# Seven block products for two more gate and up tiles, with the token factors made in the order of their use

## The diff under test

`PLAIN`, the number of tiles that are not made by seven block products, goes from 4 to 2 in both stages. `by_halves` and its helpers go; each stage has 6 whole weight units instead of 10 and two more chunks of weights for seven products. The token factors are made in the order of use: all four quadrants and two differences before the up result of tile 1 is scaled, two differences and all seven low parts in the down product of tiles 0 and 1. That down product now goes over all four pairs of banks. The buffers of `tok` and the ring of split weight parts have new places.

```diff
-PLAIN, SEVEN, NQ = 4, 7, 4
+PLAIN, SEVEN, NQ = 2, 7, 4
-FFN_UNITS = 10
+FFN_UNITS = 6
+def first_pair(m):
+    return (2, 3, 0, 1, 2, 3, 2, 3)[m]
...
 # VectorE
+            def first_tokens(f):
+                quadrant(f, 4, 0, 1)
+                tokens_sum(f, 1, 4, 0, 8)
+            def other_tokens(f):
+                quadrant(f, 3, 1, 1)
+                quadrant(f, 5, 1, 0)
+                tokens_sum(f, 4, 3, 4, 13)
             def ffn(f, finish=None):
-                u = U_HALVES[f]
-                quadrant(f, 2, 0, 1)
+                tokens_sum(f, 2, 3, 1, 13)
                 add_tile(f, 0, 0)
+                tokens_lo(f, 0)
+                tokens_sum(f, 6, 5, 2, 19)
                 add_tile(f, 0, 1)
-                quadrant(f, 3, 1, 1, 0, 2)
+                tokens_lo(f, 1)
                 add_tile(f, 0, 2)
-                quadrant(f, 3, 1, 1, 2, 4)
+                tokens_lo(f, 2)
+                part_lo(f, 0)
                 add_tile(f, 0, 3)
-                tokens_lo(f, 2)
-                add_tile(f, 0, 4)
                 tokens_lo(f, 3)
-                for m in range(5, DT):
-                    add_tile(f, 0, m)
-                split_lo(u + 3)
-                split_lo(u + 4)
-                tokens_again(f, 4, 1)
...
-                tokens_lo(f, 4)
-                tokens_lo(f, 5)
+                part_lo(f, 1)
+                for i in range(4, SEVEN):
+                    add_tile(f, 0, i)
+                    tokens_lo(f, i)
+                add_tile(f, 0, DT - 1)
...
 # VectorE, first stage
             proj_final(3)
-            tokens_lo(0, 0)
+            first_tokens(0)
+            split_lo(9)
             dve.wait_ge(unit_done, U_MEM[3] + 1)
-            quadrant(0, 1, 0, 0)
-            split_lo(9)
-            tokens_lo(0, 1)
+            other_tokens(0)
             ffn_up(0, U_FIRST[1][1], 1)
...
 # VectorE, second stage
             split_lo(U_FFN2 + 4)
-            tokens_lo(1, 0)
+            first_tokens(1)
             ffn_gate(1, U_FFN2 + 2, 1)
             split_lo(U_FFN2 + 5)
-            quadrant(1, 1, 0, 0)
-            tokens_lo(1, 1)
+            other_tokens(1)
             ffn_up(1, U_FFN2 + 3, 1)
...
 # TensorE, down_plain
                 for m in range(2, DT):
-                    pe.wait_ge(down_added, ADD_COUNT * f + m - 1)
+                    if m == 2:
+                        pe.wait_ge(gate_scaled, GT * (f + 1))
+                    elif m == 3:
+                        pe.wait_ge(up_scaled, PLAIN * (f + 1))
+                    else:
+                        pe.wait_ge(down_added, begin + (1, 2, 5, 6)[m - 4])
...
 # TensorE, ffn
-                by_halves(f, 0, u, 0)
                 down_plain(f)
-                by_halves(f, 0, u, 1).then_inc(unit_done, 1)
...
-                by_halves(f, 1, u + 5, 1).then_inc(unit_done, 1)
                 for n in range(NPART):
```

More of the change, by code:

```diff
@@ L63 @@
 UNITS = U_FFN2 + FFN_UNITS
-U_HALVES = (U_SB - 6, UNITS - 6)
+U_END = (U_SB, UNITS)
 CHUNKS = TILES7 + NGRP - 1
 def w_slot(k):
-    return (k + (k >= U_HALVES[0] + 3) + (k >= U_SB) + (k >= U_HALVES[1] + 3)) % NW
+    return k % NW
 def w_free(k):
-    for u in U_HALVES:
-        if u + 3 <= k < u + 6:
-            return u + 2 if k < u + 5 else u + 3
     return k - NW + 1
@@ L96 @@
     CHUNK += [("tile", _t)]
-    if _t % 2 == 1:
+    if _t % 2 == 1 and _t > 3:
         CHUNK += [("pair", (_t - 3) // 2)]
@@ L382, in layer @@
         mT = at("mT", AR + 24 * K, [P, DT, MEM])
-        oh = at("oh", AR + 56 * K, [33, TOE])
+        oh = at("oh", AR + 72 * K, [33, TOE])
         mT_hi = at("mT_hi", AR + 16 * K, [P, DT, MEM], F32R)
@@ L386, in layer @@
         rel = at("rel", sm + 224, [33, 6])
-        toe = at("toe", AR + 62 * K, [2, TOE])
+        toe = at("toe", AR + 78 * K, [2, TOE])
         EXT = AR + 72 * K
@@ L403, in layer @@
         b_sum_lo = [at(f"b_sum_lo{i}", EXT + 6 * K + 2 * K * i, [P, 512], F32R) for i in range(3)]
-        TOK_HI = (AR + 40 * K, AR + 32 * K, HL + 16 * K, HH, AR + 56 * K, AR + 64 * K, HL + 16 * K, HL + 24 * K)
-        TOK_LO = (AR + 48 * K, AR + 24 * K, HL + 24 * K, HH + 8 * K, HH + 16 * K, HL, HH + 24 * K, HL + 8 * K)
-        TOK_FULL = (AR + 48 * K, AR + 24 * K, HH + 24 * K, HL, HH + 16 * K, HL, HH + 24 * K, HL + 8 * K)
+        TOK_HI = (HL, HL + 8 * K, HH + 16 * K, HL + 16 * K, HL + 24 * K, HH + 24 * K, AR + 64 * K)
+        TOK_FULL = (AR + 40 * K, AR + 56 * K, HH, AR + 24 * K, AR + 48 * K, AR + 32 * K, HH + 8 * K)
         tok_hi = [at(f"tok_hi{i}", o, [P, 4, 512], F32R) for i, o in enumerate(TOK_HI)]
-        tok_lo = [at(f"tok_lo{i}", o, [P, 4, 512], F32R) for i, o in enumerate(TOK_LO)]
+        tok_lo = [at(f"tok_lo{i}", o, [P, 4, 512], F32R) for i, o in enumerate(TOK_FULL)]
         tok = [at(f"tok{i}", o, [P, 4, 512]) for i, o in enumerate(TOK_FULL)]
-        raw2 = [at("raw2_0", RAW, [P, 2, 1024]), at("raw2_1", WH + 4 * K, [P, 2, 1024])]
-        RING = (WH, WL, WL + 4 * K, WL + 8 * K)
+        raw2 = [at("raw2_0", RAW, [P, 2, 1024]), at("raw2_1", WH + 8 * K, [P, 2, 1024])]
+        RING = (WH + 4 * K, WL + 4 * K, WH, WL + 8 * K)
         q_hi = [at(f"q_hi{i}", o, [P, 512], F32R) for i, o in enumerate(RING)]
@@ L596, in after_slot @@
             else:
-                eng.wait_ge(unit_done, U_HALVES[f] + (4, 4, 5, 6)[n])
+                eng.wait_ge(unit_done, U_END[f] - (GT if n < 2 else 0))
         def after_chunk(eng, f, c, *halves):
@@ L742, in chunks @@
                         if c == 0:
-                            sp.wait_ge(split_done, U_HALVES[f] + 6)
+                            sp.wait_ge(split_done, U_END[f] - 1 + half)
                         elif c == 1:
-                            sp.wait_ge(unit_done, U_HALVES[f] + 6)
+                            sp.wait_ge(unit_done, U_END[f])
                         else:
@@ L889, in split_hi @@
                 act.wait_ge(raw_in[k % NRAW], 16 * (k // NRAW + 1 + (CHUNKS // 2 if k >= U_SB else 0)))
-                if k in (U_SB, U_SB + 1):
+                if k == U_SB:
+                    act.wait_ge(part_done, NPART - 2)
+                elif k == U_SB + 1:
                     act.wait_ge(part_split, NPART)
@@ L928, in tokens_hi @@
             def tokens_hi(f, i):
[L930 to L937, removed]
-                nc.scalar.activation(tok_hi[i][:], tok[i][:], ACT.Copy).then_inc(tok_hi_done, 1)
[L940 to L945, removed]
+                act.wait_ge(unit_done, U_END[f] - GT)
+                act.wait_ge(tok_made, TOK_COUNT * f + (4, 9, 19, 13, 18, 17, 20)[i])
+                if i == SEVEN - 1:
+                    act.wait_ge(up_scaled, PLAIN * (f + 1))
+                nc.scalar.activation(tok_hi[i][:], tok[i][:], ACT.Copy).then_inc(tok_hi_done, 1)
             def whole_hi(f, t):
                 act.wait_ge(part_done, NPART * f + part_at("pair", ND, 4) + 1)
-                act.wait_ge(glu_done, (TILE_COUNT - 2) * f + a_count(t) - 2)
+                act.wait_ge(glu_done, TILE_COUNT * f + a_count(t))
                 nc.scalar.activation(a_hi[t % 4][:], a_full[t % 4][:], ACT.Copy).then_inc(a_hi_done, 1)
             def pair_hi(f, g, i):
-                if g == 1:
-                    act.wait_ge(unit_done, U_HALVES[f] + 2)
-                    act.wait_ge(up_scaled, PLAIN * (f + 1))
-                else:
-                    act.wait_ge(part_done, NPART * f + part_at("pair", g - 1, SEVEN - 1) + 1)
-                    act.wait_ge(glu_done, (TILE_COUNT - 2) * f + a_count(2 * g + 1) - 2)
+                act.wait_ge(glu_done, TILE_COUNT * f + a_count(2 * g + 1))
+                if g > 1:
+                    act.wait_ge(part_done, NPART * f + part_at("pair", g - 1, SEVEN - 1) + 1)
+                else:
+                    act.wait_ge(unit_done, U_END[f])
+                    act.wait_ge(toe_out, 16)
                 if i >= 3:
@@ L1010, in behind_part @@
                 if p == 0:
-                    if t < PLAIN + 2:
-                        act.wait_ge(unit_done, U_HALVES[f] + 2)
+                    if t < 6:
+                        act.wait_ge(unit_done, U_END[f])
                     else:
@@ L1028, in behind_part @@
                 elif t == FT - 1:
-                    act.wait_ge(glu_done, (TILE_COUNT - 2) * f + a_count(t) - 3)
+                    act.wait_ge(glu_done, TILE_COUNT * f + a_count(t) - 1)
                     act.wait_ge(part_done, NPART * f + part_at("pair", ND, 5) + 1)
                     nc.scalar.activation(a_hi[s][:, T1], a_full[s][:, T1], ACT.Copy).then_inc(a_hi_done, 1)
-                    act.wait_ge(glu_done, (TILE_COUNT - 2) * f + a_count(t) - 2)
+                    act.wait_ge(glu_done, TILE_COUNT * f + a_count(t))
                     nc.scalar.activation(a_hi[s][:, T0], a_full[s][:, T0], ACT.Copy).then_inc(a_hi_done, 1)
             def ffn(f):
-                u = U_HALVES[f]
[L1038 to L1046, removed]
+                tokens_hi(f, 0)
                 part_hi(f, 0)
```

(92 more changed lines are left out.)

52 lines of the change are left out of this document (11 added, 41 removed).

## The program it belongs to

```python
def _swiglu(h, w_gu, w_down):
    a, b = jnp.split(h @ w_gu, 2, axis=-1)
    return (jax.nn.silu(a) * b) @ w_down

x = x + 0.5 * _swiglu(_rmsnorm(x, ffn1_norm[l]), ffn1_w_gu[l], ffn1_w_down[l])
...                                   # attention branches, merged into x
x = x + 0.5 * _swiglu(_rmsnorm(x, ffn2_norm[l]), ffn2_w_gu[l], ffn2_w_down[l])
```

## Where the time went without the edit

| what | value |
|---|---|
| median of 3 runs | 2168.15 us (2166.7 to 2168.75) |
| the profiled execution | 2167.03 us, its span 2165.1 us |
| TensorE matmuls | busy 2146.0 us, 99%, x9968 |
| VectorE | busy 1584.1 us, 73% |
| ScalarE, GpSimd | 911.7 us (42%), 468.8 us (22%) |
| chain that ended last | PE 92%, DVE 5%, issue 1%, ACT 1% |
| granted clock of TensorE | 1.00 |
| `tok` differences, L1473, 128x2048 | median 2322 ns, x8 |
| `tok_lo`, L1462, 128x2048 | median 2285 ns, x16 |
| `tok_hi` (ScalarE), L938, 128x2048 | median 1920 ns, x16 |
| 60 to 100 us | PE busy 39.98, DVE 35.90 |
| 140 to 180 us | PE busy 39.32, DVE 30.43 |
| 1580 to 1620 us | PE busy 40.00, DVE 27.61 |

### One profiled run, no edit

One profiled execution on the slowest core, in us unless ns is written; L12 is line 12 of the kernel. 1 busy time (PEld: TensorE's weight loads), 2 busy tenths in 40 slices (PEclk: granted clock), 3 DMA queues, 4 the chain that ended last, 5 costly groups with the idle time before them and its releaser, 6 DMA issues.

```text
span 2165.1 us, 26379 instructions
## 1 busy us (share of the span) xinstructions
PE 2146.0 (99%) x9968; PEld 1733.8 (80%) x9968; DVE 1584.1 (73%) x1809; ACT 911.7 (42%) x1433; POOL 468.8 (22%) x396
## 2 busy tenths in 40 slices
PE   8999999999999999999999999999999999999999
PEld 7788888888887777777778888888888888888887
DVE  7978888888888788777536343355778888888885
ACT  6334333443445777846443111133333344343433
POOL 3013333323333122221000000002013332333330
PEclk9999999999999999999999999999999999999999
DMA  5211111111113200011112111131111111111113
GB/s 174 63 59 59 50 58 59 59 47 42 59 59 105 88 30 20 20 49 40 40 21 78 49 49 52 56 127 39 49 49 59 59 59 42 47 59 59 54 54 98
DMA packets 47630, 126.55 MB, mean 58 GB/s; under 512 B 4301, under 2 KB 20973, under 8 KB 47248
## 3 DMA queue, kind: packets, MB, share of 16 engines
q1 hardware_dynamic: 45600, 112.61, 16.2%
q10 hardware_dynamic: 912, 10.11, 1.3%
q0 software_dynamic: 992, 2.15, 0.5%
HBM read 116.42 MB, written 9.87 MB: 58 GB/s over the span
## 4 chain that ended last, share of the span: by engine, by line
PE 92%; DVE 5%; issue 1%; ACT 1%; DMA 0%; POOL 0%; SPq 0%; DVEq 0%; ACTq 0%
PE ps L2153 91%; DVE h_lo L1410 1%; DVE tok_lo L1462 1%; PE ps L2770 0%; DVE xT L1755 0%; DVE q_lo L1581 0%; PE ps L2705 0%; DVE h_lo L2065 0%; DVE xT L1488 0%; PE ps L2865 0%; DVE w_lo L1403 0%; DMA x_nat<-in_x 0%; ACT sb_l L1212 0%; POOL sb_l L829 0%; DVE a_lo L1534 0%
## 5 line engine op out<-in xcount | busy, mean ns | idle before, releaser
L2153 PE MATMUL ps<-tok_hi,q_hi 128*128 128x512 f32 x1008 | 392.7, 390 | 1.4 <-issue 1.0
L2153 PE MATMUL ps<-tok_lo,q_hi 128*128 128x512 f32 x1008 | 392.2, 389 | 0.0
L2153 PE MATMUL ps<-tok_hi,q_lo 128*128 128x512 f32 x1008 | 392.1, 389 | 0.0
L2153 PE MATMUL ps<-h_hi,w_hi 128*128 128x512 f32 x960 | 373.2, 399 | 1.7 <-ACT h_hi L1135 1.1
L2153 PE MATMUL ps<-h_lo,w_hi 128*128 128x512 f32 x960 | 363.9, 391 | 2.6 <-DVE h_lo L1410 2.1
L1547 DVE TENSOR_TENSOR xT<-xT,ps 128x1024 f32<-128x1024 f32 x252 | 302.8, 1218 | 60.2 <-PE ps L2153 49.0
L2153 PE MATMUL ps<-h_hi,w_lo 128*128 128x512 f32 x960 | 305.4, 390 | 0.0
L2153 PEld LDWEIGHTS ps<-tok_hi,q_hi 128*128 128x128 f32 x1008 | 189.2, 188 | 42.7 <-issue 2.4
L2153 PEld LDWEIGHTS ps<-h_hi,w_hi 128*128 128x128 f32 x960 | 179.9, 188 | 51.3 <-issue 15.7
L2153 PEld LDWEIGHTS ps<-tok_hi,q_lo 128*128 128x128 f32 x1008 | 189.2, 188 | 39.3
L2153 PEld LDWEIGHTS ps<-tok_lo,q_hi 128*128 128x128 f32 x1008 | 189.3, 188 | 38.9
(11 more groups left out here) (309 smaller groups left out, 3706.6 us busy)
## 6 DMA issues: line engine op xcount, KB each, us to landing
raw<-in_weights SPq DMA_DIRECT2D x195, 512.0 KB, 3.6
x_keep<-xT ACTq DMA_DIRECT2D x1, 4096.0 KB, 12.4
x_back<-x_keep ACTq DMA_DIRECT2D x1, 4096.0 KB, 12.2
x_nat<-in_x SPq DMA_DIRECT2D x7, 512.0 KB, 7.3
out<-y_nat SPq DMA_DIRECT2D x7, 512.0 KB, 3.2
toe_keep<-toe_row ACTq DMA_DIRECT2D x2, 704.0 KB, 6.2
m_nat<-in_mem SPq DMA_DIRECT2D x1, 1024.0 KB, 7.9
d_fB<-d_f_keep POOLq DMA_DIRECT2D x2, 512.0 KB, 6.3
```

The source lines that it names most:

```text
L2153: return pe.matmul(o, a, b, start=start, stop=stop, skip_group_check=True)
```

## A guess before measuring

It took TensorE, working 99% of the span, as the bound. Waits of 16 and 13 us in the two stages, less 10.9 us of matmuls and about 1 us of small waits, gave 17 us longer: 2185 us, range 2177 to 2192.

## Measured

Slower: a run takes 1.1% more time than it did.

The changed kernel took 2191.2 us (median of 4, 2189.61 to 2191.98) against 2167.4 us: slower, ratio 1.0109 (95% interval 1.0096 to 1.0121), or 23.8 us. The prediction was 2185 us, its range 2177 to 2192. The profiled execution took 2190.45 us, its span is 2188.5 us.

A forecast was written before the change was run, and what follows sets the result against it.

The forecast's parts named there:

- small waits of before: Small TensorE waits of the kernel before, forecast to go with the change: about 1 us less.
- The matmuls saved: Tiles 2 and 3 of each stage: 84 matmuls instead of 96, 48 fewer in all, 10.9 us saved.
- The first stage's first wait: First stage, before the down product: TensorE waits about 8 us for VectorE's up scaling and toe copies, ending near 89.5.
- The fifth addition: First down product, each stage: the seventh column tile waits 7 us for VectorE's fifth addition to xT.
- The second stage's first wait: Second stage, first down product: a_lo ready near 1559.3, TensorE free at 1554.0, so a wait of 5.3 us.
- The small waits forecast beside these: Further small TensorE waits: 1 us in the first stage, 0.6 us behind the fifth addition in the second.
- The step that failed: Sum over both stages: 29 us of waits, less 10.9 of matmuls and about 1 of earlier waits, 17 us longer.

## Review

### Why the forecast of a loss was right, and its size too small

The forecast: seven block products for two more tiles in each stage save 48 matmuls, 10.9 us, but VectorE's work on the token factors, made before beside 192 matmuls of tiles 2 and 3, now has only the 96 of the first down product; TensorE waits 29 us for it, about 1 us of small waits of before goes; 17 us longer in all. Measured: 23.8 us longer (ratio 1.0109).

**The main cause** is VectorE's work between the last gate product and the first block product. TensorE waits for it twice in each stage, 9.66 and 5.88 us in the first, 5.61 and 5.68 us in the second, 26.8 us in all. With that work on the factors left out and the matmuls kept, the kernel took 2164.2 us, 27.0 less. Its second part is TensorE's clock: it is granted at 0.50 (1.2 GHz) during and just after such waits, and the matmuls behind them lose 8.9 us more.

- **The matmuls saved, 10.9 us: right.** 9920 instead of 9968; those of tiles 2 and 3 run 0.227 us apart with no wait.
- **The first stage's first wait, forecast 8 us: 9.66.** The mechanism was as told: with the last quadrants ahead of it, VectorE scales the up result at 87.56 us (forecast 86.7) and copies toe until 90.4 (89.5). The size was off because TensorE was free 0.75 us sooner than forecast, at 80.85, and because the eight instructions of two quadrants took 7.39 us and not 5.4. GpSimd now made two weight sums beside them, from 81.86 to 84.9 us; where no sum ran beside them, in the second stage and in a kernel that scales the up result ahead of them, the eight took 5.38 us. The Trainium skill, page "GPSIMD Engine Reference", section "1. Specifications", lists GpSimd's interfaces to the on-chip memory SBUF as shared with VectorE and in contention, among other cases, when a VectorE instruction has two inputs in SBUF, as the quadrant instructions have; the trace agrees, with 2.0 us.
- **The fifth addition, forecast 7 us in each stage: 5.88 and 5.68.** With the additions taken ahead of the low parts the kernel took 2177.0 us, and these waits were 0.9 and 0.5. In the first stage the wait was shorter than forecast since TensorE, after the longer first wait and at the low clock, came to it 2.8 us later (109.1 us, forecast 106.3), not since VectorE was quicker: the fifth addition ended at 114.9 us, forecast 113.2.
- **The second stage's first wait, forecast 5.3 us: 5.61.** The number is near by luck, for two parts of it were off and cancel. Counted from the end of tile 1's up product (1549.9 us before, 1564.6 after), `a_lo` was forecast 9.4 us later and was ready after 8.3, since the gate scaling came 0.6 us later in that count and not 2.8 (the product of gate and up, 2.33 us beside a GpSimd sum and not 1.23, took 1.1 us of that back); and TensorE was forecast free after 4.1 us and was free after 2.9, behind 12 matmuls. The small waits forecast beside these, 1.6 us in all, did not show as waits.
- **The step that failed: the sum held waits and matmuls at full clock only.** 96 matmuls of the down product take 21.8 us at 0.227. From 90.51 to 122.30 us, less the wait of 5.88, they took 25.9, and in the second stage 26.6: 4.1 and 4.8 us that the sum did not have. With extra matmuls put where TensorE waits, the granted clock stayed at 1.00 and the kernel took 2185.3 us, 5.9 less. The other 3 us of the 8.9 are not won: TensorE then comes sooner to the fifth addition, which ends only 1.2 us sooner in each stage, so that part of the gain is lost to VectorE's work. The Trainium skill, page "TensorE: Matmul & The Clock Gate", section "Wait — 56ns, not 53.3ns?", gives 426.7 ns from start to start at the low clock for 512 columns; the trace agrees, with 0.42 to 0.43 us.
- **A term left out: the way into the attention block.** The low part of its first weights is now made one step of the last down product later, since their buffer is freed by the last step but one. TensorE waits 2.5 and 1.2 us for them, against 2.1 us for `h_lo` before, and behind the first of these runs 8 matmuls in 3.4 us instead of 1.8, at the low clock. The two stretches there are 1.9 us longer together.

In sum, in span: 26.8 us of waits, 8.9 of low clock and 1.9 between the stages, less 10.9 of matmuls, 0.75 for a start that came earlier and 1.4 behind the second stage, is 24.6; 23.4 were measured. The other 1.2 us are time that the kernel before spent in the two stages beyond its matmuls at 0.227 us apart (66.0 and 65.9 us for 288 of them, 65.3). The small waits of before, forecast as about 1 us that goes, were 0.7 us behind each of the two stretches and are gone; they are within the stretches between and behind the stages.

Neither order alone repairs the change. Scaling the up result earlier cut the first stage's wait for the toe copies from 9.7 to 1.9 us but raised its waits for additions from 5.9 to 12.5 us; over both stages the waits grew from 26.8 to 28.8 us and the low clock's cost from 8.9 to 11.1 (2195.3 us). Taking the additions early won 14.2 us and still left 2177.0 us, 9.6 above the kernel before. Both together took 2183.1 us: they waited 15.6 us, 1.0 less than with the additions alone early, but lost 12.3 us to the low clock instead of 5.0. The kernel before had room: its 24 matmuls of tile 2 ahead of the down product covered the scaling, the toe copies and `a_lo`. Even with nearly no factor work the changed kernel, without those 24, kept 1.9 and 3.0 us of waits, and was 3.3 us faster than the kernel before instead of the 10.9 of its matmuls.

Left open: whether splitting the attention block's first weights earlier wins back its 1.9 us; whether starting the first stage's down product in a pair of banks that the toe copies don't free, so that 12 matmuls run ahead of `a_lo` as in the second stage, shortens the 9.66 us; and why the stretch behind the second stage is 1.4 us shorter where 0.7 us of waits of before explain only half.

### What to carry to other kernels

When a change saves work on the bound engine by taking out a stretch of it, first list what the other engines did beside that stretch and add up whether it fits in what is left: here VectorE worked 36 us from the up scaling to the last addition (87.56 to 124.84 us, 1.28 idle) against 21.8 us of down product. An addition that frees a bank goes ahead of work whose user comes later: that order alone was worth 14.2 us. Price a wait of some microseconds on TensorE with the slow matmuls behind it: here 8.9 us on top of 26.8, of which holding the clock up won back 5.9.

### What the runs showed of the hardware

A wait's length did not settle how long the clock was low. After 1.86 us for the toe copies, the kernel with the factor work left out did its first matmuls 0.23 us apart, was low from 84.1 us on and back at 87.5; the kernel with both the scaling and the additions taken early was low at once, from 83.43 to 89.5 us. The granted clock of the latter there, in stages of 4 us (window, length, then busy us and instructions of PE, weight loads, DVE, ACT and POOL, granted clock, DMA share, GB/s):

```profile
84.00:88.00 4.00, 4.00 (x11) 3.14 (x10) 3.93 (x3) 4.00 (x4) 3.19 (x2) 0.50 0.01 3
88.00:92.00 4.00, 4.00 (x16) 3.13 (x15) 4.00 (x7) 0.42 (x1) 0.00 (x0) 0.82 0.00 0
```

So here four waits of 0.9 to 3.2 us with matmuls between them cost more at the low clock (8.0 us in that stage) than one long wait, in whose idle time the clock was low anyway, and a short one (9.66 and 0.88 us, and 2.8 us lost, in the same stage of the kernel with the additions alone early).

GpSimd's sums beside VectorE lengthened some single instructions by about 1 us: the cast of `a_hi`, 0.69 us alone, took 1.67, and the subtraction behind it 2.19 instead of 1.22, while a weight sum ran, and the first of the sums took 2.84 us instead of about 1.3. It is not always VectorE that loses: in the second stage of the changed kernel a difference of token factors kept its 2.28 us beside a sum that took 3.68. VectorE in the first stage of the kernel with the scaling alone early, then GpSimd there:

```profile
84.39 1.67 DVE L1420 CAST a_hi<-a_full 128x1024 fp32r<-128x1024 f32 x1
86.09 2.19 DVE L1424 TENSOR_TENSOR a_lo<-a_full,a_hi 128x1024 fp32r<-128x1024 f32 x1
```

```profile
82.66 2.84 POOL L804 TENSOR_TENSOR q_sum<-raw 128x512 f32<-128x512 f32 x1 [42.44 <-DMA raw<-in_weights]
85.58 1.62 POOL L807 TENSOR_TENSOR raw<-q_sum,raw 128x512 f32<-128x512 f32 x1
```
